# The attention map times x as three fp32r products, with both operands split into a high and a low part

## The diff under test

`px` now takes both operands as fp32r (the 32-bit form that TensorE takes in one instruction a product) in a high and a low part, and makes three products high*high, high*low and low*high of each one that it made before. x is split on the core: ScalarE writes the high part x*(1/rms), rounded to fp32r, into the place of kv_hi and kv_lo, and VectorE writes the low part over the raw x. The map no longer gets 1/rms; ScalarE drains its high part (`wth`) and VectorE the low part (`wtl`). Two homes of items (av.1 and wb0.0) move to the place of the keys KA and so are loaded after A's scores. All five lists of order are new; in them `px` stands as one run of four steps behind `own mg2.3`, and `cw` moves ahead of `px 3`.

```diff
-STREAM = """bq.0 bq.1 cmp.0 aq.0 ag.0 aq.1 ag.1 ak.0 bg.0 bg.1 cg.0 cg.1 ak.1 mg0.0 ph.0 mg0.1 mg0.2 ph.1 ph.2 mg1.0 mg0.3 ph.3 av.0 mg1.1
-    mg1.2 mg2.0 mg1.3 mg2.1 cu.0 cu.1 xt.0 mg2.2 xt.1 mg2.3 wb2.0 wb1.0 av.1 wb2.1 wo.0 wb1.1 wb0.0 wb0.1 wo.1 wo.2 wo.3""".split()
+STREAM = """bq.0 bq.1 ag.0 aq.0 cmp.0 ag.1 aq.1 bg.0 cg.0 cg.1 ak.0 bg.1 ak.1 ph.0 mg0.0 mg0.1 ph.1 ph.2 mg0.2 ph.3 mg0.3 mg1.0 mg1.1 av.0
+    mg1.2 xt.0 mg1.3 cu.0 cu.1 mg2.0 mg2.1 mg2.2 xt.1 mg2.3 av.1 wb1.0 wb2.0 wo.0 wb1.1 wb2.1 wb0.0 wb0.1 wo.1 wo.2 wo.3""".split()
...
-    htr, own mg1.2, phi2, own mg1.3, sc 0, sc 1, kctr, pv 1, own cu.0, csc, pt 1, sc 2, own cu.1, cpt, sc 3, own mg2.0, pv 2,
-    own mg2.1, pt 3, ctr, own mg2.2, px 0, own mg2.3, px 1, px 2, gtr cg, px 3, cw, pva, own wb2.0, own wb2.1, own wb1.0, otr,
-    own wb1.1, own wb0.0, own wb0.1, own wb0.2, mtr 0, own wo.0, mtr 1, own wo.1, own wo.2, own wo.3
...
+    pt 9, own mg0.2, own ph.2, pt 10, ktr ak 0, own mg0.3, pt 11, ktr ak 1, own ph.3, ktr ak 2, htr, pv 1, phi2, own mg1.0,
+    own mg1.2, own mg1.1, kctr, ktr ak 3, own mg1.3, sc 0, sc 1, csc, own cu.0, own cu.1, cpt, sc 2, sc 3, pt 1, own mg2.0, ctr,
+    own mg2.1, pv 2, pt 3, own mg2.2, own mg2.3, px 0, px 1, px 2, gtr cg, cw, px 3, pva, own wb2.0, own wb2.1, own wb1.0, otr,
+    own wb1.1, own wb0.0, own wb0.1, mtr 0, own wb0.2, own wo.0, mtr 1, own wo.1, own wo.2, own wo.3
 """
...
-    ptd 11, htr, phi2, drain mg1, ex 0, ex 1, kctr, csc, drain cu, cpt, ex 2, ex 3, pxd 0, ctr, pxd 1, drain mg2, gtr cg, pxd 2,
-    pxd 3, oas, otd, xr, mtr 0, mtr 1, out 0, out 1
...
+    phi2, kctr, ktd ak 3, ex 0, late, ex 1, csc, drain mg1, xs 0, drain cu, cpt, ex 2, ex 3, xs 1, ctr, xs 2, xs 3, wth 1,
+    wth 3, drain mg2, pxd 0, pxd 1, pxd 2, pxd 3, gtr cg, oas, otd, xr, mtr 0, mtr 1, out 0, out 1
...
-    mx 0, mx 1, kctr, drain pv1, ps 1, csc, cps, mx 2, mx 3, ps 3, drain pv2, ptd 1, ptd 3, drain cw, oas, oan, merge 2,
-    merge 1, merge0 0, merge0 1, final 0, final 1
...
+    ktd ak 3, kctr, drain pv1, mx 0, mx 1, csc, cps, ps 1, mx 2, mx 3, xs 0, ps 3, xs 1, xs 2, wtl 1, wtl 3, xs 3, drain pv2,
+    drain cw, oas, oan, merge 2, merge 1, merge0 0, merge0 1, final 0, final 1
...
@@ -165,9 +167,6 @@
             return c.enter_context(nc.sbuf_tensor(name, shape, dt))
 
         ring = sb("ring", [P, NSLOT, ITEM], F32)
-        early = ExitStack()
-        home_kv = sb("home_kv", [P, 2, ITEM], F32, early)
-        early.close()
         early = ExitStack()
         hp, sA, sB = (sb(n, [P, NK, QH], F32, early) for n in ("hp", "sA", "sB"))
         pooled = sb("pooled", [P, 4, NK, Q], F32, early)
@@ -217,21 +216,31 @@
         xw_sb = sb("xw_sb", [P, NHEAD + 4 * 2 * SEQ], F32, early)
         early.close()
         T2 = sb("T2", [P, 2, G, SEQ], F32)
+        early = ExitStack()
+        WT_lo = sb("WT_lo", [P, NT, AH, Q], F32R, early)
+        early.close()
         X = sb("X", [P, LP, 2, G * CP], F32)
 
-        WT = sb("WT", [P, NT, AH, Q], F32)
+        WT_hi = sb("WT_hi", [P, NT, AH, Q], F32R)
         PT = sb("PT", [P, NT, HPG, P], F32)
 
         early = ExitStack()
         misc = sb("misc_sb", [P, misc_in.shape[1]], F32, early)
         iota_k, iota_c = sb("iota_k", [P, SEQ], F32, early), sb("iota_c", [P, CP], F32, early)
         early.close()
+        early = ExitStack()
+        home_ka = sb("home_ka", [P, 2, ITEM], F32, early)
+        early.close()
         KA_hi, KA_lo = sb("KA_hi", [P, AH, SEQ], F32R), sb("KA_lo", [P, AH, SEQ], F32R)
 
         early = ExitStack()
         xr, y_, mT = sb("xr_sb", [P, BW], F32, early), sb("y_", [P, BW], F32, early), sb("mT", [P, NK, Q], F32, early)
         oA = sb("oA", [P, 4, Q], F32, early)
         home_h = sb("home_h", [P, 3, ITEM], F32, early)
+        early.close()
+        early = ExitStack()
+        sb("ahead_of_homes", [P, 2 * BW + NK * Q + 4 * Q], F32, early)
+        x_low = sb("x_low", [P, NT, D], F32R, early)
         early.close()
         hT_hi, hT_lo = sb("hT_hi", [P, NK, SEQ], F32R), sb("hT_lo", [P, NK, SEQ], F32R)
 
@@ -306,6 +315,7 @@
         scores, maxed, exped, scaled = sem("scores"), sem("maxed"), sem("exped"), sem("scaled")
         x_pad, x_made = sem("x_pad"), [sem("x_made_dve"), sem("x_made_pool")]
         kc_ss, kc_rs, kc_done, ptc_zero = sem("kc_ss"), sem("kc_rs"), sem("kc_done"), sem("ptc_zero")
+        xhi_done, xlo_done, wt_hi_done = sem("xhi_done"), sem("xlo_done"), sem("wt_hi_done")
         wt_done, px_made, px_copied = sem("wt_done"), sem("px_made"), sem("px_copied")
         oa_done, merged, out_done = sem("oa_done"), sem("merged"), sem("out_done")
         dve_link, act_link, pool_link = sem("dve_link"), sem("act_link"), sem("pool_link")
@@ -324,8 +334,15 @@
         def item(name):
             if name in HOMES:
                 i = HOMES.index(name)
-                return home_h[:, i, :] if i < 3 else home_kv[:, i - 3, :]
+                return home_h[:, i, :] if i < 3 else home_ka[:, i - 3, :]
             return ring[:, RING.index(name) % NSLOT, :]
+
+        def x_raw(t):
+            return item(f"xt.{t // 2}")[:, (t % 2) * D:(t % 2 + 1) * D]
+
+        def x_hi(t):
+            half = (kv_hi, kv_lo)[t // 2][:, :, :].rearrange("p u n -> p (u n)")
+            return half[:, (t % 2) * D:(t % 2 + 1) * D]
 
         def wait_loaded(eng, name):
             if name in HOMES:
@@ -453,6 +470,10 @@
 
             eng.wait_ge(scores, max(sc_jobs.index(("sc", u)) for u in range(AH, AH + 2 * HPG)) + 1)
 
+        def of_pair(w, a):
+
+            return w[:, :, :, :].rearrange("p k (m j) q -> p k m j q", j=2)[:, :, :, a // 2, :]
+
         def halves(v):
 
             return v[:, 0:4 * Q].rearrange("p (j m q) -> p m j q", j=2, m=2)
@@ -493,7 +514,7 @@
                 if name in HOMES:
                     sp.wait_ge(kv_made, KV_ALL)
                     if HOMES.index(name) >= 3:
-                        wait_own(sp, "cu.1")
+                        sp.wait_ge(scores, max(sc_jobs.index(("sc", u)) for u in range(AH)) + 1)
                     sp.dma_start(item(name), src).then_inc(home_in[HOMES.index(name)], 16)
                     continue
                 n = RING.index(name)
@@ -743,6 +764,14 @@
                     if units[a][0] == "W":
                         wait_made(act, "pv0")
                     free_tr(act.activation(PT[:, :, units[a][1], :], tr_bank.rearrange("p (k q) -> p k q", k=NT), ACT.Copy))
+                elif kind == "xs":
+                    wait_loaded(act, f"xt.{a // 2}")
+                    act.wait_ge(rt_done, 1)
+                    wait_own(act, "cu.1")
+                    act.activation(x_hi(a), x_raw(a), ACT.Copy, scale=rt[:, a:a + 1]).then_inc(xhi_done, 1)
+                elif kind == "wth":
+                    wait_pt_made(act, a)
+                    act.activation(of_pair(WT_hi, a), sc_bank(a).rearrange("p (k m q) -> p k m q", k=NT, m=2), ACT.Copy).then_inc(wt_hi_done, 1)
                 elif kind == "pxd":
                     act.wait_ge(px_made, a + 1)
                     if a == 0:
@@ -1026,12 +1055,14 @@
                         link(dve.reciprocal(c, sums))
                         dve.tensor_scalar(Pr[:, n % 2, :], Pr[:, n % 2, :], c, G3[:, a_, 1:2] if u == "S" else G3[:, a_, 2:3],
                                           ALU.mult, ALU.mult).then_inc(scaled, 1)
-                elif kind == "ptd":
-                    wait_pt_made(dve, a)
-                    dve.wait_ge(rt_done, 1)
-                    w = WT[:, :, :, :].rearrange("p k (m j) q -> p k m j q", j=2)[:, :, :, a // 2, :]
-                    m = sc_bank(a).rearrange("p (k m q) -> p k m q", k=NT, m=2)
-                    dve.tensor_tensor(w, m, bc(rt, [P, NT, 2, Q]), ALU.mult).then_inc(wt_done, 1)
+                elif kind == "wtl":
+                    dve.wait_ge(wt_hi_done, maps_a.index(a) + 1)
+                    wait_own(dve, "ph.3")
+                    low(of_pair(WT_lo, a), sc_bank(a).rearrange("p (k m q) -> p k m q", k=NT, m=2), of_pair(WT_hi, a)).then_inc(wt_done, 1)
+                elif kind == "xs":
+                    dve.wait_ge(xhi_done, a + 1)
+                    dve.scalar_tensor_tensor(x_low[:, a, :], x_raw(a), rt[:, a:a + 1], x_hi(a).bitcast(F32),
+                                             ALU.mult, ALU.subtract).then_inc(xlo_done, 1)
                 elif kind == "oas":
                     j = sq_jobs.index(step)
                     dve.wait_ge(sq_done, j + 1)
@@ -1373,15 +1404,14 @@
                 elif kind == "px":
                     if a == 0:
                         pe.wait_ge(wt_done, 2)
-                        wait_loaded(pe, "xt.0")
-                        wait_loaded(pe, "xt.1")
+                        pe.wait_ge(xlo_done, NT)
                     wait_copied(pe, "ak", a)
                     for i in range(2):
                         k = 2 * a + i
                         for t in range(NT):
```

(49 more changed lines are left out.)

## The program it belongs to

```python
h = rms_norm(x, norm_g)
z = h @ w_in                       # aq, ak, av, ag, ... are column blocks of z
# per head: two softmax maps (masked, over 512 keys), folded to one
w = p[:, :, 0] - lam * p[:, :, 1]
oa = w @ va                        # va = h @ (the av columns of w_in)
oa = rms_norm(oa, a_subln_g) * (1 - lam_init)
ya = (oa * silu(ag)) @ w_branch[0]
```

## Baseline

| | |
|---|---|
| median of 3 executions | 188.55 us (188.24 to 190.42) |
| the profiled execution | 190.22 us |
| its span on the slowest core (core 4) | 188.7 us |
| spans of all cores | 185.0 to 188.7 us |
| mean granted clock of TensorE, core 4 | 0.991 |
| busy, share of span: PE / PEld / DVE / ACT / POOL | 95% / 65% / 50% / 36% / 15% |
| DMA, busy share of the 16 engines, 118 to 131 us | 0.98, 335 GB/s |
| 131.0 to 145.4 us | 1.00, 336 GB/s |
| 145.4 to 161.7 us | 0.99, 338 GB/s |
| 161.7 to 175.0 us | 1.01, 338 GB/s |
| 175.0 to 188.7 us | 0.41, 142 GB/s |
| idle of PE ahead of an instruction, whole span | 2.3 us for the first hT_hi, 1.4 at the start, 0.6 for mT, 0.6 for Pr, 0.3 issue |
| chain that ended last | PE 92%, DMA 4%, ACT 1%, issue 1% |

### One profiled run, no edit

One profiled execution on the slowest core, in us unless ns is written; L12 is line 12 of the kernel. 1 busy time (PEld: TensorE's weight loads), 2 busy tenths in 40 slices (PEclk: granted clock), 3 DMA queues, 4 the chain that ended last, 5 costly groups with the idle time before them and its releaser, 6 DMA issues.

```text
span 188.7 us, 3730 instructions; the slowest of 8 cores (185.0 to 188.7 us)
## 1 busy us (share of the span) xinstructions
PE 180.1 (95%) x1180; PEld 122.8 (65%) x1180; DVE 93.9 (50%) x183; ACT 68.1 (36%) x151; POOL 27.9 (15%) x48
## 2 busy tenths in 40 slices
PE   6599999999999999999998999999999999999893
PEld 6478887756687678878575356346844588944561
DVE  0257874868676867485112898835444000123401
ACT  3276760276343246653106526343050214100000
POOL 5100000343523000050001781010000000010000
PEclk9969999999999999999999999999999999999999
DMA  4999999999369970799999699999999999999912
GB/s 95 234 340 321 349 326 339 337 325 340 130 212 280 304 321 0 215 266 274 361 339 346 222 293 280 308 360 347 328 339 333 342 332 347 342 335 333 350 41 56
DMA packets 8259, 53.51 MB, mean 284 GB/s; under 512 B 944, under 2 KB 1200, under 8 KB 2224
## 3 DMA queue, kind: packets, MB, share of 16 engines
q1 hardware_dynamic: 7792, 52.62, 85.6%
q10 hardware_dynamic: 448, 0.66, 1.1%
HBM read 53.01 MB, written 0.26 MB: 282 GB/s over the span
## 4 chain that ended last, share of the span: by engine, by line
PE 92%; DMA 4%; ACT 1%; issue 1%; DVE 0%; ACTq 0%; DVEq 0%
PE PS L1205 12%; PE PS L1156 10%; PE PS L1383 8%; PE PS L1209 6%; PE PS L1211 6%; PE PS L1210 6%; PE PS L1217 5%; PE PS L1278 5%; PE PS L1281 4%; PE PS L1284 4%; PE PS L1161 4%; PE PS L1172 4%; DMA xw_sb<-xw 4%; PE PS L1166 2%; PE PS L1188 2%; PE PS L1365 2%
## 5 line engine op out<-in xcount | busy, mean ns | idle before, releaser
L1205 PE MATMUL PS<-ring,ho 128*64 128x512 f32 x96 | 22.8, 601 | 0.0
L1156 PE MATMUL PS<-ring,ho 128*64 128x256 f32 x160 | 18.5, 382 | 0.0
L1156 PEld LDWEIGHTS PS<-ring,ho 128*64 128x64 f32 x160 | 11.0, 137 | 6.4 <-issue 1.5
L1383 PE MATMUL PS<-WT,home_h 128*128 128x256 f32 x64 | 14.5, 382 | 0.0
L732 ACT ACTIVATE Pr<-PS,st 128x512 f32<-128x512 f32 x12 | 8.2, 686 | 17.1 <-DVE st L1011 11.6
L547 POOL TENSOR_TENSOR st<-st,half_pow 128x4 f32<-128x4 f32 (+2 forms) x11 | 14.0, 1272 | 1.6
L1383 PEld LDWEIGHTS PS<-WT,home_h 128*128 128x128 f32 x64 | 11.9, 190 | 3.1 <-issue 1.6
L1209 PE MATMUL PS<-kv_hi,hT_hi 128*128 128x512 f32 x32 | 13.0, 406 | 0.0
L815 DVE TENSOR_TENSOR kv_lo<-ring,kv_hi 128x512 fp32r<-128x512 f32 x16 | 10.6, 686 | 4.4 <-ACT kv_hi L630 3.8
L1205 PEld LDWEIGHTS PS<-ring,ho 128*64 128x64 f32 x96 | 6.3, 136 | 10.0 <-issue 9.9
L1211 PE MATMUL PS<-kv_hi,hT_lo 128*128 128x512 f32 x32 | 12.7, 396 | 0.0
(11 more groups left out here) (254 smaller groups left out, 330.1 us busy)
## 6 DMA issues: line engine op xcount, KB each, us to landing
ring<-wst SPq DMA_DIRECT2D x40, 1024.0 KB, 13.2
home_h<-wst SPq DMA_DIRECT2D x3, 1024.0 KB, 16.3
ring<-xw SPq DMA_DIRECT2D x2, 1024.0 KB, 15.5
home_kv<-wst SPq DMA_DIRECT2D x2, 1024.0 KB, 18.9
xw_sb<-xw SPq DMA_DIRECT2D x3, 512.0 KB, 9.7
misc_sb<-misc SPq DMA_DIRECT2D x1, 800.0 KB, 19.1
xw_sb<-xw SPq DMA_DIRECT2D x1, 536.0 KB, 6.9
w_sb<-w SPq DMA_DIRECT2D x1, 256.0 KB, 19.2
```

Source lines behind the costliest of these rows:

```text
L1156: ins = pe.matmul(bank[rows_(m), 0:HB], ho[:, k, HALO:QH], w[:, o:o + HB], start=k == 0, stop=k == NK - 1)
L1205: ins = pe.matmul(bank[rows_(n), :], ho[:, k, HALO:QH], w[:, o:o + BW], start=k == 0, stop=k == NK - 1)
L1383: ins = pe.matmul(PS[:, a, i * AH * Q:(i + 1) * AH * Q], x_, WT[:, t, :, :].rearrange("p h q -> p (h q)"), start=t == 0, stop=t == NT - 1)
```

## On the chip

Run time went up by 1.9%.

The kernel became slower: 192.13 and 192.55 us, against 188.1 to 188.6 us in three executions of the kernel before and 190.4 to 190.7 us in four, ratio 1.0193 with a 95% interval of 1.0109 to 1.0277. Timed again on another chip the ratio was 1.0116 (1.0062 to 1.017), 190.67 against 188.13 us.

The account below looks back on a forecast made before the run. TensorE was taken to bound the kernel from 118 us to the end of px, so px time is kernel time. 188.55 - 2.5 (px) + 0.5 (new wait) = 186.5 us, between 184.9 and 188.8.

Parts of the forecast that it names:

- the new order elsewhere is worth some tenths either way: Steps reordered outside px and the split: some tenths of a us gained or lost, entered as nothing in the sum.
- px itself: The 96 px products of 256 columns: 0.12 to 0.13 us each, 11.5 to 12.5 us together, gaining 2.0 to 3.0 us.
- the rival: In px, weight loads not hidden: near 0.2 us a product, px 19 us, kernel about 193.5 us; slower by over 2%: 0.07.
- The tie between the split and TensorE: Behind cu.1: ScalarE about 9 us, VectorE about 11, TensorE about 11.4 ahead of px; 0 to 1 us new wait.
- a second bound: Weight stream's end: DMA full to about 179 us, wo.2 needs wo.3 at 181.8; gain beyond 3 us ends waiting.

## Review

### Why the prediction was wrong

The prediction was 186.5 us, 2 us faster, and at most 188.8 us: 2.5 us less for px, 0.5 us of new wait for the split, and nothing for the new order of the rest. The kernel took 192.1 to 192.6 us beside 188.1 to 190.7 us, ratio 1.0193 (1.0109 to 1.0277).

**The main cause is the new lists of order.** With them alone, and px in float32 as before, the kernel took 192.15 us against 188.08 us, ratio 1.0209 (1.0164 to 1.0255). The changed kernel on a chip at full clock took 190.67 us against 188.13 us, ratio 1.0116 (1.0062 to 1.017): the split and the fp32r products win back only part of what the lists lose, 2.3 us of 4.0 in the medians of the cores' spans (185.6 us before, 189.6 with the lists alone, 187.3 with both) and 1.5 us by the slowest cores. With the old lists, and only some steps between pv 1 and px set as in the change, the same split was faster than the kernel before, 187.36 us against 188.13 us, ratio 0.9958 (0.9936 to 0.9981), and 3.3 us faster than the changed kernel on the same chip.

**The step that failed is the term "the new order elsewhere is worth some tenths either way".** It stands in the sum as nothing, and it measured +4.07 us. It was the only term with no row behind it, although the diff rewrites all five lists from the first line. TensorE was busy for 95% of the span before, so a new order had little to win, and to lose needed only that one list of another engine be late. The lists show one such place: in VectorE's list the gating of zbg (the gate of mixer B) stood behind the softmax step ps 4 and now stands behind ps 6 and xb 0 (which writes X), while TensorE's transposes of zbg moved forward, from behind sc 8 to ahead of sc 7. The chain of waits of the changed kernel runs through just that, on core 3 (start us, us; then the timeline's line of the transposes):

```profile
74.60 2.93 DVE X L493 x2
77.78 1.12 DVE zbg L1009
```

```profile
79.25 0.41 PE L1248 MATMUL PS<-ident,zbg 128*128 128x128 f32 x2 [0.84 <-DVEq L1013]
```

xb 0 takes 2.9 us, the gating follows it, and TensorE waits 0.8 us for it. With the lists alone the same wait is 0.8 to 0.9 us on every core. The transposes of zh wait 0.9 us for the drain of ph, and the first products wait for kv_lo, up to 0.9 us on a core. The wait for the merge, 0.8 us, costs little, for the wait for mT behind it, 0.6 us, is gone. Less the two waits of 0.6 us that are gone, these named waits come to 1.3 to 2.3 us by core. All idle time of TensorE together grew by 3.4 us with the lists alone, from 6.45 to 9.81 us in the medians of the cores, so the rest is in smaller gaps and in waits for transfers of up to 1.0 us. How the loss divides among the five lists was not tested: a run that moved four of TensorE's steps took away the wait for zbg and brought new ones of 2.1 and 1.1 us.

**px itself was forecast rightly.** An fp32r product of 256 columns was put at 0.12 to 0.13 us and px at 11.5 to 12.5 us. The products start 0.12 us apart and px takes 11.56 us against 14.21, a gain of 2.65 us, in the changed kernel, and 11.53 to 11.66 us in each other kernel with the split where the clock stayed at full. The load of 128*128 weights is hidden behind 256 columns, so the rival, loads that are not hidden, 0.2 us a product and 193.5 us in all, did not come about. Products of 32 columns with such a load each start 0.11 us apart in these traces, hardly less than those of 256 columns, so there the load sets the pace. The Trainium skill, "TensorE: Matmul & The Clock Gate", section "LDWEIGHTS (loading the stationary operand)", puts a load at the number of its columns over 1.2, in ns, an estimate of 107 ns for 128; the pitch of 0.11 us agrees, though the profile shows each such load as 0.19 us long.

**The tie between the split and TensorE was a tie.** The forecast was that ScalarE needs 9 us and VectorE 11 us behind cu.1, against 11.4 us of TensorE, and 0 to 1 us of wait. In the changed kernel px found its last operand 0.6 us old. With the old lists it waited 1.3 to 2.4 us by core, and with only some steps between pv 1 and px set as in the change, 0.6 to 1.3 us. So part of the new order is what the split needs, and that part is cheap; the rest of it is what costs, and 2.8 us of the 4.0 are lost before pv 0, at 88 us.

**The end of the weight stream was named as a second bound, and it was met sooner than forecast.** It was put at a gain beyond 3 us. In the changed kernel the slowest cores waited 0.7 and 1.0 us for wo.3 although they came to it about 2 us later than the kernel before does. The reason is again an order: two items of weights changed places in the stream, so the last two of them were issued together, 0.4 us apart and some 4 us later than the first of them before, and the DMA engines' share fell to 0.63 ahead of it. With float32 px and the same lists TensorE comes later and no core waits for wo.3. This is also where a part of the 2.65 us went: by the slowest cores the changed kernel is only 1.5 us under its lists with float32 px (190.67 and 192.15 us, on two chips). The slowest core of the changed kernel's trace also waited 2.2 us for the first hT_hi; single cores of the kernel before do so as well, up to 2.7 us, so this is not the change's.

**The clock explains a part on one chip, and is not settled.** There cores 0 and 1 ran at 0.81 from 168.5 and 168.7 us to the end in the changed kernel, and core 1 took 20.1 us for the stretch that core 3 did in 17.8 us; this made them the slowest of the cores that are read. On another chip the changed kernel showed no such stretch and was slower by 1.2%. On a third even the kernel before ran at mean clocks of 0.954 to 0.986, and the new lists with float32 px had a stretch at 0.81 for 15.1 us from 171 us on, on four cores: there it needed no fp32r products. That denser products brought it on on the first chip is possible and not shown.

### What to carry to other kernels

A change that rewrites the order of the whole program is two changes, and each is to be priced. Where one engine is busy 95% of the time, ask of every step moved on the others whether what it feeds is still ready in time, and which item of a stream frees the slot of which later one. If the arithmetic is sound and the time is not, put it into the old order first, with only the steps moved that it needs: here that turned a loss of 1.2% into a gain of 0.4%.

### What the runs showed of the hardware

- A wait of TensorE of some 2 us was mostly, and not always, followed by a granted clock of 0.50, 1.2 GHz, for 3.4 us. With the split in the old lists seven cores waited 1.9 to 2.4 us for x_low; on five of them the clock fell, the pitch of px rose from 0.12 to 0.21 us and px took 13.1 us in place of 11.5. With four steps moved all eight cores waited 2.1 us for a drain, and on seven the clock fell. Waits of 0.6 to 1.3 us for x_low had no such stretch behind them. In the first 10 us of the program the clock fell after a wait of 2.3 us on one core of the kernel before, and did not after waits of 1.9 to 2.7 us on four cores of that and the changed kernel. So a wait of 2 us on a busy TensorE can cost more than its length.
- A granted clock of 0.81 came on one chip for 15.1 us at a time on all four cores of a die, from near 15 us and from near 170 us on, and on its other die for 9 to 13 us and then for at most 6.1 us. On the first chip it came for 20 to 23 us on two cores only, and in the same execution for 160 us on all four cores of the other die. The Trainium skill, "TensorE: Matmul & The Clock Gate", section "Seeing it yourself", tells of a peak-current limit that takes the whole die to 13/16 of the clock. The level agrees, 0.81; the reach does not always, since cores 2 and 3 stayed at 1.000 while cores 0 and 1 of their die were at 0.81, and here the measurement decides.
